# Two of eight heads of the first expert tile scored in the mixer stage, six in the expert stage

**Profiler page.** The page is one execution under the profiler, slowest core; times in us unless marked ns, Lnnn a source line. Parts: engine busy times, 40 slices in busy tenths (PEclk is TensorE's granted clock), DMA queues, the critical chain, the costliest instruction groups (busy, mean ns, idle before and its releaser), DMA issues. The chain is left out here.

```text
span 4645.6 us, 54461 instructions
## 1 busy us (share of the span) xinstructions
PE 3804.8 (82%) x18768; PEld 1967.2 (42%) x18768; DVE 2987.5 (64%) x6135; ACT 1666.5 (36%) x5125; POOL 1643.1 (35%) x1486
## 2 busy tenths in 40 slices
PE   5998888788887887887886777887788788788777
PEld 2566755343342442442442334685444244343222
DVE  2734457586676676685775896444867678577544
ACT  1112330333434434434442344333233434434333
POOL 0003430344444443444442332242244444344332
PEclk8998999999999999999998998898899999999999
DMA  6101182999999999999998997004499999999998
GB/s 249 50 30 76 40 316 77 406 421 421 421 411 422 420 409 405 422 418 421 418 412 336 407 390 285 24 3 154 173 421 421 421 421 413 421 413 421 420 421 340
DMA packets 274340, 1506.58 MB, mean 324 GB/s; under 512 B 25648, under 2 KB 75696, under 8 KB 103696
## 3 DMA queue, kind: packets, MB, share of 16 engines
q0 software_dynamic: 184320, 1342.26, 70.0%
q1 hardware_dynamic: 89744, 160.85, 9.7%
HBM read 1490.85 MB, written 12.16 MB: 324 GB/s over the span
## 5 line engine op out<-in xcount | busy, mean ns | idle before, releaser
L2678 PE MATMUL ps<-low,pediag 128*128 128x512 f32 x2304 | 1109.7, 612 | 238.0 <-ACT pediag L2602 235.7
L2485 DVE CUSTOM_DVE_ANT_0 low<-low,hc 128x1024 f32<-128x1024 f32 x576 | 706.2, 1226 | 432.4 <-DMA low<-in_experts_dram,eid 417.9
L2464 POOL DMA_INDIRECT low<-in_experts_dram,eid x570 | 607.8, 1066 | 869.2 <-PE ps L2678 806.2
L2678 PEld LDWEIGHTS ps<-low,pediag 128*128 128x128 f32 x2304 | 404.2, 190 | 876.9 <-ACT pediag L2602 560.5
L2678 PE MATMUL ps<-wide,pediag 128*128 128x512 f32 x1280 | 609.3, 611 | 161.9 <-ACT pediag L2602 155.7
L2594 ACT ACTIVATE low<-peact 128x1 f32<-128x1 f32 x1152 | 232.4, 202 | 1406.6 <-DVE peact L2485 1405.9
L2678 PE MATMUL ps<-wide_last,pediag 128*128 128x512 f32 x1024 | 496.3, 617 | 136.7 <-ACT pediag L2602 131.7
L2485 DVE CUSTOM_DVE_ANT_0 wide<-wide,hc 128x1024 f32<-128x1024 f32 x320 | 392.1, 1225 | 227.3 <-DMA wide<-in_experts_dram,eid 196.1
L2464 POOL DMA_INDIRECT wide<-in_experts_dram,eid x316 | 362.9, 1149 | 460.8 <-PE ps L2678 448.4
L2602 ACT ACTIVATE pediag<-cst,low 128x128 f32<-128x128 f32 x1152 | 462.4, 401 | 42.1 <-PE ps L2678 3.8
L2485 DVE CUSTOM_DVE_ANT_0 low<-wide_last,hc 128x1024 f32<-128x1024 f32 x256 | 313.7, 1225 | 211.2 <-DMA wide_last<-in_experts_dram,eid 205.2
(11 more groups left out here) (461 smaller groups left out, 4895.3 us busy)
## 6 DMA issues: line engine op xcount, KB each, us to landing
arena<-in_w_mod_dram SPq DMA_DIRECT2D x24, 1024.0 KB, 15.0
arena<-in_peer_wq_dram SPq DMA_DIRECT2D x8, 2048.0 KB, 21.0
scmw<-in_w_mod_dram SPq DMA_DIRECT2D x12, 1024.0 KB, 6.4
qkvT<-x_rows SPq DMA_DIRECT2D x21, 512.0 KB, 7.7
low<-in_experts_dram,eid POOLq DMA_INDIRECT x597
pjw<-in_w_in_dram SPq DMA_DIRECT2D x18, 512.0 KB, 3.8
plw<-in_w_in_dram SPq DMA_DIRECT2D x18, 512.0 KB, 17.3
wide<-in_experts_dram,eid POOLq DMA_INDIRECT x405, 9.0
```

Of the source, the lines that this page charges most:

```text
L2464: nc.gpsimd.indirect_dma_start(rows[g % RING], None, table, bass.IndirectOffsetOnAxis(eid[:, j % 2, k:k + 1], 0)).then_inc(e_in[g % RING], 16)
L2485: nc.vector.tensor_tensor_reduce(out=dot_out if final else rows[g % RING][:, 0:D], in0=rows[g % RING][:, 0:D], in1=hc[:, j % 2, :], scale= ...
L2678: last = nc.tensor.matmul(ps[:, half, :], diag[:, g % DIAGS, :], rows[g % RING][:, D + half * 512:D + (half + 1) * 512], start=k == 0, sto ...
```

**Timings so far.**

- time of the profiled execution: 4647.37 us
- its span: 4645.6 us
- TensorE, VectorE, ScalarE, GpSimd busy: 82%, 64%, 36%, 35%
- gathers of expert rows (software_dynamic queue): 1342.26 MB, 70.0% of 16 engines' span
- most of the expert stages: 421 GB/s
- first dots of the first expert stage begin at: 827.77 and 829.15 us

**Task.**

```python
def _peer(h, wq, keys, u_tab, v_tab):
    qr = (hf @ wq).reshape(T, PEER_HEADS, 2, PEER_DH)
    s = jnp.einsum("thpd,hpkd->thpk", qr, keys).astype(jnp.float32)
    sv, si = lax.top_k(s, PEER_TOPK)
    cand = (sv[:, :, 0, :, None] + sv[:, :, 1, None, :]).reshape(T, PEER_HEADS, -1)
    cid = (si[:, :, 0, :, None] * PEER_NKEYS + si[:, :, 1, None, :]).reshape(T, PEER_HEADS, -1)
    fv, fi = lax.top_k(cand, PEER_TOPK)
    eid = jnp.take_along_axis(cid, fi, axis=-1).reshape(T, -1)
    gw = jax.nn.softmax(fv, axis=-1).astype(h.dtype).reshape(T, -1)
    ...
        act = jax.nn.gelu(jnp.einsum("tkd,td->tk", u_tab[eb], hb))
        return jnp.einsum("tk,tkd->td", gb * act, v_tab[eb])
```

**Patch.** The mixer stage scores heads 0 and 1 alone, and takes their softmax there. Heads 2 to 7 of the first tile are scored during its own slots in the expert stage, a query every 3 slots from slot 2, with expert numbers and softmax for each pair of heads. The second tile's scoring then starts at slot 38 instead of 20, also a query every 3 slots; later tiles keep 5. Gathers wait for the pair of heads that they need. The output products use four PSUM banks from the third on instead of two.

```diff
+HEADS_AHEAD = 2
...
     FIRST = 3
     PARTS = 4
-    BETWEEN = {2 * q - 4: q for q in range(FIRST, HALVES)}
+    UNITS = 2 * HEADS_AHEAD
+    BETWEEN = {2 * q - 4: q for q in range(FIRST, HALVES) if 2 * q - 4 <= UNITS}
+    bank_of = lambda q: q if q < 2 else (q - 2) % 4
+    gated_for = lambda q: 0 if q < 2 or q in (4, 5) else q - 1 if q < 4 else q - 3
...
-                for m in range(HP + 1):
-                    if m % 4 == 0 and m < HP:
+                for m in range(UNITS + 1):
+                    if m % 4 == 0 and m < UNITS:
...
-                for h in range(PH):
+                for h in range(HEADS_AHEAD):
                     sc.pick(0, 2 * h)
                     sc.pick(0, 2 * h + 1)
                     sc.combine(h)
-                    if h == PH - 1:
-                        sc.less_max()
+                    if h == HEADS_AHEAD - 1:
+                        sc.less_max(slice(0, HEADS_AHEAD))
...
-                for q in range(2 + PH, HALVES):
+                sc.softmax(0, slice(0, HEADS_AHEAD))
+                for q in range(2 + HEADS_AHEAD, HALVES):
                     add(q)
-                sc.softmax(0)
...
-    H_AT = 8
-    Q_AT, Q_STEP = 20, 5
+    LATE = HP - 2 * HEADS_AHEAD
+    LATE_AT, LATE_STEP = 2, 3
+    q_step = lambda j: LATE_STEP if j == 1 else 5
+    q_at = lambda j: LATE_AT + LATE * LATE_STEP if j == 1 else 20
+    h_at = lambda j: q_at(j) - 9 if j == 1 else 8
+    p_at = lambda j: q_at(j) + 2 * q_step(j) - 2
+    c_at = lambda j: p_at(j) + q_step(j) + 2
...
+    late_pick = lambda n: LATE_AT + (n + 2) * LATE_STEP - 2
+    late_part = lambda h: late_pick(2 * (h - HEADS_AHEAD) + 1) + 3
...
+                    elif j == 0 and k >= HEADS_AHEAD * TOPK and k % (2 * TOPK) == 0:
+                        pool.wait_ge(sc.eid_ready, k // (2 * TOPK) - HEADS_AHEAD // 2 + 1)
...
+                def late_piece(k):
+
+                    n = unit_at(k, late_pick(0), LATE_STEP)
+                    if 0 <= n < LATE:
+                        sc.pick(0, 2 * HEADS_AHEAD + n)
+                    for h in range(HEADS_AHEAD, PH):
+                        at = k - late_part(h)
+                        if at == -1:
+                            sc.combine(h)
+                            if h % 2:
+                                sc.less_max(slice(h - 1, h + 1))
+                        elif h % 2 and 0 <= at < 6:
+                            step = (sc.place_of, sc.key_there, sc.key_number)[at % 3]
+                            step(h // 2, at // 3, 4)
+                            if at == 5:
+                                sc.expert_number(0, h // 2, 4)
+                        elif h % 2 and at == 6:
+                            sc.softmax(0, slice(h - 1, h + 1))
...
+                        if i == 0:
+                            late_piece(k)
```

More of the change, by code:

```diff
@@ L1932, in __init__ @@
         self.nc, self.kit, self.L, self.before = nc, kit, L, before
+        self.start = 2 * HEADS_AHEAD * before
+        self.tops = self.softs = self.numbers = 0
         (self.ss_ready, self.ms_ready, self.root_ready, self.h_ready, self.h_turned, self.hT_ready, self.q_ready,
@@ L1959, in query_copy @@
     def query_copy(self, j, q):
-        self.nc.scalar.wait_ge(self.q_ready, (j - self.before) * HP + q + 1)
+        self.nc.scalar.wait_ge(self.q_ready, j * HP + q - self.start + 1)
         self.nc.scalar.activation(self.q_sb[:, q % 2, :], self.kit.ps[:, 4 + q % 2, 0:P], ACT.Copy
@@ L1964, in scores_copy @@
     def scores_copy(self, j, q):
-        n = (j - self.before) * HP + q
+        n = j * HP + q - self.start
         self.nc.scalar.wait_ge(self.s_ready, n + 1)
@@ L1970, in scores_copy, with exponentials @@
                                   ).then_inc(self.s_copied, 1)
-    def exponentials(self, j):
-        self.nc.scalar.wait_ge(self.top_ready, j - self.before + 1)
-        self.nc.scalar.activation(self.gn, self.gn, ACT.Exp).then_inc(self.soft_ready, 1)
+    def exponentials(self, heads):
+        self.tops += 1
+        self.nc.scalar.wait_ge(self.top_ready, self.tops)
+        self.nc.scalar.activation(self.gn[:, heads, :], self.gn[:, heads, :], ACT.Exp).then_inc(self.soft_ready, 1)
     def turn_h(self, j):
@@ L2041, in combine, with less_max, softmax @@
         self.link(self.top16(self.fv[:, h, :], self.fi[:, h, :], self.cand, self.rest))
-    def less_max(self):
-        self.nc.vector.tensor_tensor(self.gn, self.fv, self.fv[:, :, 0:1].to_broadcast([P, PH, TOPK]), ALU.subtract
+    def less_max(self, heads):
+        n = heads.stop - heads.start
+        self.nc.vector.tensor_tensor(self.gn[:, heads, :], self.fv[:, heads, :],
+                                     self.fv[:, heads, 0:1].to_broadcast([P, n, TOPK]), ALU.subtract
                                      ).then_inc(self.top_ready, 1)
[L2047 to L2053, removed]
+    def softmax(self, j, heads):
+        nc, link, n = self.nc, self.link, heads.stop - heads.start
+        self.softs += 1
+        nc.vector.wait_ge(self.soft_ready, self.softs)
+        link(nc.vector.tensor_reduce(self.gsum[:, 0, heads], self.gn[:, heads, :], AXX, ALU.add))
+        link(nc.vector.reciprocal(self.gsum[:, 1, heads], self.gsum[:, 0, heads]))
+        link(nc.vector.tensor_tensor(self.kit.gw[:, j % 2, :].rearrange("p (h k) -> p h k", k=TOPK)[:, heads, :],
+                                     self.gn[:, heads, :],
+                                     self.gsum[:, 1, heads][:, :, None].to_broadcast([P, n, TOPK]), ALU.mult))
     def matches(self, parts):
@@ L2084, in expert_number @@
         nc.vector.tensor_tensor(num[:, 0, n], num[:, 0, n], num[:, 1, n], ALU.add).then_inc(self.num_ready, 1)
-        nc.vector.wait_ge(self.num_ready, (j - self.before) * parts + part + 1)
+        self.numbers += 1
+        nc.vector.wait_ge(self.num_ready, self.numbers)
         nc.vector.tensor_copy(self.kit.eid[:, j % 2, n], num[:, 0, n]).then_inc(self.eid_ready, 1)
@@ L2115, in mix_out @@
         bufs = {**score_rows(qkvT),
-                "hT": sb("hT", [P, KD, P])[:], "q": sb("q", [P, 2, P])[:], "sv": sb("sv", [P, HP, TOPK])[:],
+                "hT": qkvT[:, :, :].rearrange("p c n -> p (c n)")[:, 8 * D:9 * D].rearrange("p (k n) -> p k n", k=KD),
+                "q": sb("q", [P, 2, P])[:], "sv": sb("sv", [P, HP, TOPK])[:],
                 "sif": sb("sif", [P, HP, TOPK])[:], "fv": sb("fv", [P, PH, TOPK])[:], "gn": sb("gn", [P, PH, TOPK])[:],
@@ L2175, in _ @@
                     sp.wait_ge(stored[b], 16 * ((n_tiles + 1 - b) // 2))
+                for part in range(4):
+                    sp.wait_ge(wq_in[part], 16)
             @block.tensor
@@ L2195, in product @@
                         pe.wait_ge(w_in[half], 16)
-                    else:
-                        pe.wait_ge(gated, q - 1)
+                    elif gated_for(q):
+                        pe.wait_ge(gated, gated_for(q))
+                    if q >= 4:
+                        pe.wait_ge(copied, n_tiles)
                     for k in range(KD):
-                        last = nc.tensor.matmul(ps[:, q % 2, :], mixT[:, k, t * P:(t + 1) * P],
+                        last = nc.tensor.matmul(ps[:, bank_of(q), :], mixT[:, k, t * P:(t + 1) * P],
                                                 w[:, k, half * 512:(half + 1) * 512], start=k == 0, stop=k == KD - 1)
@@ L2217, in _ @@
                             turn(i)
-                    if m < HP:
+                    if m < UNITS:
                         sc.query(0, m)
@@ L2224, in _ @@
                 for q in range(FIRST, HALVES):
-                    if q not in (BETWEEN[m] for m in range(HP + 1) if m in BETWEEN):
+                    if q not in BETWEEN.values():
                         product(q)
@@ L2270, in _ @@
                         sc.scores_copy(0, m - 1)
-                sc.exponentials(0)
+                sc.exponentials(slice(0, HEADS_AHEAD))
             @block.vector
@@ L2302, in add @@
                         dve.wait_ge(sum_ready, q - 1)
-                    nc.vector.tensor_tensor(yb[:, half, :], ps[:, q % 2, :], gate_c[:, cols], ALU.mult
+                    nc.vector.tensor_tensor(yb[:, half, :], ps[:, bank_of(q), :], gate_c[:, cols], ALU.mult
                                             ).then_inc(gated, 1)
@@ L2358, in peer @@
     A_AT, A_TURN = 30, 106
-    H_AT = 8
-    Q_AT, Q_STEP = 20, 5
[L2361 to L2364, removed]
+    LATE = HP - 2 * HEADS_AHEAD
[5 more added lines that the diff above has]
+    c_at = lambda j: p_at(j) + q_step(j) + 2
+    n_at = lambda j: [c_at(j) + 2 * q_step(j) * 3 + 1, c_at(j) + 2 * q_step(j) * 7 + 1]
+    e_at = lambda j: n_at(j)[1] + 12
+    late_pick = lambda n: LATE_AT + (n + 2) * LATE_STEP - 2
+    late_part = lambda h: late_pick(2 * (h - HEADS_AHEAD) + 1) + 3
+    late_numbers = PH // 2 - HEADS_AHEAD // 2
     stream = lambda j: int(tiles[j] >= NC)
@@ L2401, in peer @@
         yr = bufs["hT"].rearrange("p k n -> p (k n)") if final else xr[:]
```

(56 more changed lines are left out.)

**Outcome.** Run time went up by 0.72%.

| | before | after |
|---|---|---|
| time, median | 4654.35 us of 4 runs (4648.75 to 4662.48) | 4689.02 us of 4 runs (4685.07 to 4690.52) |
| ratio, 95% interval | | 1.0072 (1.0053 to 1.0090): 0.7% slower |
| profiled execution, its span | 4647.37, 4645.6 us | 4688.11, 4686.3 us |

A fourth run of before makes its median 4654.35 us, where the forecast went from 4658.55 us. The two profiled executions lie 40.7 us apart, the medians 34.7 us. What follows reads the two traces and so accounts for the 40.7 us.

What follows compares the result with a forecast made beforehand. It took TensorE, with VectorE close behind, to bound the mixer stage, and gathers at 421 GB/s, with VectorE busy 51 of 60 us, the expert stage. Load 72 plus waits 17 minus gain 71: about 18 us later, 4676 us (4630 to 4712).

Steps and rivals of the forecast that it cites:

- The gain of the mixer stages: Mixer stages: with twelve of sixteen queries gone, expert stages start about 37 and 34 us earlier, 71 us in all.
- the twelve queries that leave TensorE: Mixer stage: twelve of sixteen queries with their scores leave, 12/16 of 37.4 us, about 28 us of TensorE.
- a stall of 6.7 us that ends: First layer's mixer: the last product stops waiting 6.7 us behind VectorE's scoring.
- VectorE's load: Expert stage, first 86 slots: VectorE needs 250 us against 214 us for gathers; 36 us lost per layer, 72 in all.
- The waits: Expert stage: VectorE at times waits for TensorE and ScalarE, 0.3 us for each of 28 queries, some 17 us over both layers.
- The rival: No waits, small VectorE operations overlap better, each layer loses only 20 us: about 4628 us; chance of faster 0.27.

**Why the prediction was right, and where its parts were not.**

**The direction and the time were right: 4676 us were forecast, 4689.02 measured.** The step from before was 18 us in the forecast and 34.7 us by the medians. The main cause of the slower kernel, though, was a term that had been given little: VectorE waiting for scores, 31.7 us in the first tile of the first layer and 39.6 us in that of the second. With the queries and scores issued two slots sooner on TensorE and ScalarE, and nothing else changed, the changed kernel fell from 4689.0 to 4613.6 us, 0.8% under the kernel before. Without those waits the change would have been a gain of 41 us; they cost 75 us.

**The gain of the mixer stages was right.** Forecast were 37 and 34 us in the two layers. For the first the terms were the twelve queries that leave TensorE, 28 us, and a stall of 6.7 us that ends, which makes 34.7; for the second VectorE's scoring was named, without a sum. The traces show 37.6 and 31.9 us. A kernel without the waits and without VectorE's late work took 71.5 us less than before, close to the 69.5 us of this gain. The split differs a little: with all eight heads back in the mixer, and only the rest of the change kept, the expert stage of the first layer still began 10.9 us sooner than before (2.6 us in the second) and the stall was gone. So about 27 of the 37.6 us come with the moved heads, and the stall was worth more than its 6.7 us: TensorE's waits for VectorE between 690 and 800 us summed to 10.1 us before and to nothing in the changed kernel.

**VectorE's load was put twice too high.** The prediction summed VectorE's work for slots 2 to 86 of the first tile to 250 us against 214 for the gathers and lost 36 us per layer to it, 72 in all. With the queries asked two slots sooner, so that almost no wait was left, these slots took 235 us, 216.6 of them busy. The load's cost is what leaving the late work out then gave back: the first tile went from 336.4 to 318.9 us in the first layer and from 334.6 to 317.6 in the second, 34.5 us together. Most of the error is that every dot was charged the 1.38 us from one dot to the next. In this program the next dot waits until the one before has given its sum. An operation of the scoring that does not need the sum starts 1.15 us after the dot does, and behind 54 of the 84 dots of this stretch there is one, which makes some 12 us as an estimate (54 times 0.23). In the changed kernel:

```profile
863.40 1.23 DVE L2510 CUSTOM_DVE_ANT_0 wide<-wide,hc 128x1024 f32<-128x1024 f32 x1
...
864.55 0.08 DVE L2510 DVE_READ_ACCUMULATOR2_ANT peact<- 128x1 f32 x1
864.55 0.29 DVE L2027 MAX8 pesv<-qkvT 128x8 f32<-128x128 f32 x1
```

The Trainium skill says in "VectorE: DVE Perf Modes", section "The DRAIN you can't avoid", that a following operation that is not held back starts before the pipeline of the one ahead is empty. The trace agrees as far as it shows: the list operation starts 0.08 us before the dot's record ends.

**The waits were put four times too low.** The prediction named the mechanism (a pick, VectorE's top-16 list of one row of scores, now comes one slot after its scores instead of three) and gave it 0.3 us for each of 28 queries and layer, 17 us in all. In the traces 14 picks waited 31.7 us in the first layer and 14 waited 39.6 us in the second, 2.3 and 2.8 us each. Asking two slots sooner shortened the first tiles by 33.7 and 38.6 us, 72.2 us in all. The size went wrong because the scores' path was not added up. In TensorE's list a query and the scores issued for a slot stand behind the add of the slot before it. So the path runs: that earlier slot's dot, three ScalarE operations for its diagonal, its add (1.99 us for four matmul instructions), the query (1.95), the scores (0.39) and two copies. In one wait of the first layer it took from 867.25 us, where the dot began, to 873.84, where the scores' copy ended: 6.6 us. VectorE had only two more dots to do in that time, in other slots a list or some number operations beside them; here it was through at 871.24 and waited 2.6 us. The Trainium skill says of matmuls, in "TensorE: Matmul & The Clock Gate", section "The mechanism", that they start and end strictly in program order; the trace agrees, the query at 871.35 us following the add that began at 869.53.

**The two errors met.** A loss of 72 plus 17 us was forecast, 89; the first tiles lost 108.3, of which 72.2 were waits and about 35 load. The sum was near because the term too large and the term too small partly cancelled, and that was luck. The rival, that the waits would not appear and the time would fall to about 4628 us, did not come about in the change. It is what the kernel with sooner queries then showed, at 4613.6 us.

**TensorE was not what held it.** Three slots and a query are about 8.1 us of TensorE by a count of busy times, above the 7.5 us of three gathers. But with VectorE's late work left out TensorE went from one late query to the next in 7.16 us and, busy for 29.97 of 30 us, kept the gathers at 421 GB/s.

**The denser scoring costs by itself.** With all eight heads back in the mixer and only the second tile asked every three slots, the kernel took 4670.8 us, 15.9 more than before: its picks waited 18.9 and 16.6 us, while the first layer's expert stage began 10.9 us sooner. What the four banks are worth alone, with a query every five slots, no run shows.

The sooner queries gave back 72.2 us of the first tiles, where the recorded waits add up to 71.3; that is close enough to call the waits the cause. Of the 75.4 us between the medians some 3 us lie outside the first tiles. In the traces the sixth tile of the first layer, from its first dot to its last, took 382.4 us in the changed kernel, 378.4 with the sooner queries and 378.6 before; why, the runs leave open.

**What to carry to other kernels.**

When work of several in-order engines is tied to the steps of a loop, shortening the interval between pieces also shortens the distance between producer and consumer; keep that distance in steps apart from the interval, and set it from the sum of the whole path, not from the busy shares. Here the path from a slot's dot to the copied scores took 6.6 us, more than two slots of 2.49 us; a pick two slots behind that dot waited, one four slots behind it almost never did. If the engine that seems to set the pace is idle for a fifth of the stretch, read its waits before calling it full: here the same 216.6 us of work took 268 or 235 us. Moving work out of a stage where the transfers idle into one where they are full pays only as long as the engine that takes it has that much spare time at that place.

**What was not expected of the hardware.**

TensorE could be 99.9% busy by the records (29.97 of 30 us) without slowing the gathers, although a sum of busy times had put it 8% over their pace. The records of neighbouring products overlap: a query's record is 1.95 us and that of its scores 0.39, but the scores start 1.78 us after the query and the next add 0.22 us after them, so that a query, its scores and three adds took 7.16 us and not 8.1. And a dot with an accumulator costs VectorE 1.15 us when an independent operation follows and 1.38 us when the next dot does, which waits for it here, though both records show 1.23 us.
